# A two-layer mixture-of-experts decoder trunk: the last lot of experts taken apart by expert and by column

## The diff under test

It does five things. The last lot of each layer also takes its experts one by one as their weights land, with a few matmuls on idle data between them. Its down weights come by columns of all four experts: the left 512 columns, then two quarters of 256, and each piece is multiplied, copied and added to h by itself. The branch on the rounds stands ahead of the last two lots. Rows 2p and 2p+1 of a down matrix go to partition p, so that a partition's piece is one run of 8 KB in the other lots; the activations are turned to match. The rows of u are stored in another order, so that the two copies of the gathered tokens are contiguous; in the first lot the transposes of each half wait for its own copy, the turning of the combine weights follows the first expert, and the idle matmuls ahead of the gather are more (10 for 6, and 4 more behind the rank matmuls).

```diff
-                A.plan(("expert", l, i), RING_ORDER[i % ARENA], 2)
+                A.plan(("expert", l, i), RING_ORDER[i % ARENA], 2 if i < ITEMS - 2 else LOT)
-            nc.scalar.activation(by_depth(1), bank[3][:, :].rearrange("s (d k) -> s d k", k=KD),
-                                 ACT.Copy).then_inc(q.xt1_ready, 1)
+            nc.scalar.activation(xt_half(1), bank[3][:, :], ACT.Copy).then_inc(q.xt1_ready, 1)
...
+        def by_expert(q, g):
+            return q in main and g in (0, LOTS - 1)
+        def by_column(q, g):
+            return q in main and g == LOTS - 1
...
         def pe_turn_tokens(pe, q, it):
-            pe.wait_ge(q.xt0_ready, it + 1)
-            pe.wait_ge(q.xt1_ready, it + 1)
             for hf in range(2):
+                pe.wait_ge((q.xt0_ready, q.xt1_ready)[hf], it + 1)
...
+        def pe_split_experts(pe, q, g, it):
             for e in range(LOT):
+                if g and e >= 2:
+                    pe.wait_ge(q.added, (it - 1) * 4 + 2 * q.pieces + (e + 1))
+                q.landed(pe, g, e, it)
+                w = q.weights(g, e).rearrange("p (w k f) -> p k w f", w=2, k=KD)
                 for k in range(KD):
+                    if e == 0 and k % 4 == 0:
+                        pe.wait_ge(q.x_ready, it * 2 + k // 4 + 1)
                     cg = SLOTS * (k % 4)
                     ins = mm_(bank[4 + e][cg:cg + SLOTS, :].rearrange("p (w f) -> p w f", w=2),
                               xg[:, k, e * SLOTS:(e + 1) * SLOTS], w[:, k], k < 4, k >= 4)
+                q.used(ins, g, e)
+                if e == 0 and g == 0:
+                    pe_turn_weights(pe, q, it)
+                if g and e < LOT - 1:
+                    keep_warm(6, bank[1])
...
+        def pe_columns(pe, q, g, it):
...
+            q.landed(pe, g, LOT, it)
+            down(bank[4], left).then_inc(q.y_done, 1)
+            pe.wait_ge(sem("third_quarter_landed"), 16 * LOT * (q.l + 1))
+            q.used(down(bank[5][:, 0:FE], right[:, 0]), g, LOT)
+            pe.wait_ge(q.w_ready, it + 1)
+            pe.wait_ge(q.y0_ready, it + q.pieces + 1)
+            pe_combine(pe, q, g, it, 0, HALF, False)
+            q.landed(pe, g, LOT + 1, it)
+            q.used(down(bank[2][:, 0:FE], right[:, 1]), g, LOT + 1)
+            pe.wait_ge(q.y1_ready, it + 1)
+            pe_combine(pe, q, g, it, HALF, HALF + FE, True)
+            pe.wait_ge(q.y0_ready, it + q.pieces + 2)
+            pe_combine(pe, q, g, it, HALF + FE, D, False)
...
-                        one = w_down[l, i:i + 1].rearrange("e (j p) d -> p (e j) d", p=P)
+                        one = w_down[l, i:i + 1].rearrange("e (p j) d -> p (e j d)", p=P)
...
-                    nc.scalar.activation(u[:, tt, :], h[:, tt, :], ACT.Copy, scale=st[:, 4 + tt:5 + tt])\
+                    nc.scalar.activation(u[:, tt, :].rearrange("p (k d) -> p d k", k=KD),
+                                         h[:, tt, :].rearrange("p (d k) -> p d k", k=KD), ACT.Copy,
+                                         scale=st[:, 4 + tt:5 + tt])\
...
-                keep_warm(6, bank[7])
+                keep_warm(10, bank[7])
...
                 B.written(ins, ("rank", l))
-                for b in range(8):
+                keep_warm(4, bank[7])
+                for b in range(1, 8):
                     pe.wait_ge(B.free[b], upto[l][b])
-                pe_lots(pe, main[l], LOTS * l, range(LOTS - 1))
+                pe_lots(pe, main[l], LOTS * l, range(LOTS - 2))
```

More of the change, by code:

```diff
@@ L371, in trunk @@
                 B.plan(("route", l, tt), tt)
-            B.plan(("rank", l), 2)
+            B.plan(("rank", l), 0)
             upto.append(list(B.uses))
@@ L383, in __init__ @@
                 self.name, self.l = name, l
+                self.pieces = l if name == "moe" else 0
                 self.sel_built = sem(f"{name}_sel_built")
@@ L497, in in1_read, with xt_half @@
             B.release(ins, ("in1", i))
-        def by_depth(hf):
-            return xt.rearrange("s (k d) -> s d k", k=KD)[:, HD * hf:HD * (hf + 1), :]
+        def xt_half(hf):
+            return xt[:, hf * HALF:(hf + 1) * HALF]
         def act_tokens(act, q, it):
             act.wait_ge(q.x_moved, it * 4 + 2)
-            nc.scalar.activation(by_depth(1), bank[3][:, :].rearrange("s (d k) -> s d k", k=KD),
-                                 ACT.Copy).then_inc(q.xt1_ready, 1)
+            nc.scalar.activation(xt_half(1), bank[3][:, :], ACT.Copy).then_inc(q.xt1_ready, 1)
         def act_lots(act, q, it0, some):
@@ L513, in act_lots, with sums, split_lots @@
                 act_lot(act, q, g, it0 + g)
+        def by_expert(q, g):
+            return q in main and g in (0, LOTS - 1)
+        def by_column(q, g):
+            return q in main and g == LOTS - 1
+        def sums(tt, a):
+            return bank[3 * tt] if a > HALF else bank[6 + tt]
+        def split_lots(q, g):
+            return 2 * q.l + (g > 0)
         def act_lot(act, q, g, it):
-            if q in main and g == 0:
+            if by_expert(q, g):
                 for e in range(LOT):
-                    A.spent(act, q.key(0, e))
+                    A.spent(act, q.key(g, e))
                     nc.scalar.activation(part[e], bank[4 + e][:, :], ACT.Copy).then_inc(sem("part_ready"), 1)
-                act.wait_ge(sem("summed"), q.l + 1)
+                act.wait_ge(sem("summed"), split_lots(q, g) + 1)
             else:
@@ L527, in act_lot @@
             nc.scalar.activation(ys[:, 0, :], bank[4][:, :], ACT.Copy).then_inc(q.y0_ready, 1)
+            if by_column(q, g):
+                A.spent(act, q.key(g, LOT + 1))
+                nc.scalar.activation(ys[:, 1, FE:], bank[2][:, 0:FE], ACT.Copy).then_inc(q.y0_ready, 1)
         def route(dve, V, l, step):
@@ L596, in route, with count_rounds @@
             for i in range(2):
-                marked(rank, i, lambda tt: src[:, tt * EXPERTS:(tt + 1) * EXPERTS])
+                ins = marked(rank, i, lambda tt: src[:, tt * EXPERTS:(tt + 1) * EXPERTS])
+            step(dve, ins)
+        def count_rounds(dve, V, l, step):
+            src = B.read(dve, ("rank", l))
             ins = V.tensor_reduce(st[:, 14:15], src[:, TT * EXPERTS:(TT + 1) * EXPERTS], AX.X, ALU.max)
@@ L600, in route @@
             B.taken(dve, ("rank", l))
-        def count_rounds(dve, V, l, step):
             step(dve, V.tensor_scalar(rn[:, 0:ROUNDS - 1], c("limits"), st[:, 14:15], None, ALU.is_lt))
@@ L657, in dve_tokens, with weights_turned @@
             dve.wait_ge(q.x_moved, it * 4 + 1)
-            V.tensor_copy(by_depth(0), bank[2][:, :].rearrange("s (d k) -> s d k", k=KD)).then_inc(q.xt0_ready, 1)
+            V.tensor_copy(xt_half(0), bank[2][:, :]).then_inc(q.xt0_ready, 1)
         def dve_turned(dve, V, q, g, it):
             gain = par[:, PAR[f"gffn{q.l}"][0]:PAR[f"gffn{q.l}"][1]]
-            dve.wait_ge(q.w_turned, it + 1)
-            V.tensor_copy(wT[:, g % 2, :], bank[1][:, T:2 * T]).then_inc(q.w_ready, 1)
+            def weights_turned():
+                dve.wait_ge(q.w_turned, it + 1)
+                V.tensor_copy(wT[:, g % 2, :], bank[1][:, T:2 * T]).then_inc(q.w_ready, 1)
+            late = q in main and g == 0
+            if not late:
+                weights_turned()
             for hf in range(2):
@@ L669, in dve_turned @@
                                 gain[:, ks].unsqueeze(2).broadcast_to([P, 4, P]), ALU.mult).then_inc(q.x_ready, 1)
+            if late:
+                weights_turned()
         def dve_lots(dve, V, q, it0, some):
@@ L689, in dve_lots @@
                     pick(dve, V, q, it + 2)
-                q.down_done(dve, g, it)
-                V.tensor_copy(ys[:, 1, :], bank[5][:, :]).then_inc(q.y1_ready, 1)
-                for hf in range(2):
+                if by_column(q, g):
+                    A.spent(dve, q.key(g, LOT))
+                    V.tensor_copy(ys[:, 1, 0:FE], bank[5][:, 0:FE]).then_inc(q.y1_ready, 1)
+                    cuts = ((0, HALF), (HALF, HALF + FE), (HALF + FE, D))
+                else:
+                    q.down_done(dve, g, it)
+                    V.tensor_copy(ys[:, 1, :], bank[5][:, :]).then_inc(q.y1_ready, 1)
+                    cuts = ((0, HALF), (HALF, D))
+                for i, (a, b) in enumerate(cuts):
                     for tt in range(TT):
-                        dve.wait_ge(q.combined, it * 4 + (2 * hf + tt + 1))
-                        dst = h[:, tt, hf * HALF:(hf + 1) * HALF]
-                        V.tensor_tensor(dst, dst, bank[6 + tt][:, :], ALU.add).then_inc(q.added, 1)
+                        dve.wait_ge(q.combined, it * 4 + 2 * q.pieces + (2 * i + tt + 1))
+                        dst = h[:, tt, a:b]
+                        V.tensor_tensor(dst, dst, sums(tt, a)[:, 0:b - a], ALU.add)\
+                         .then_inc(q.added, 1)
         def keep_warm(n, o):
@@ L714, in pe_tokens, with pe_turn_weights @@
                 ins.then_inc(q.x_moved, 1)
+        def pe_turn_weights(pe, q, it):
```

(87 more changed lines are left out.)

## The program it belongs to

```python
# d=1024, 256 tokens, 2 layers, 32 experts of width 256, 2 experts for each token, all float32
for layer in range(2):
    h = h + mixer(rms_norm(h, norm_mix[layer]))          # attention heads, output projection
    u = rms_norm(h, norm_ffn[layer])
    combine = route(u)                                   # (tokens, experts), two nonzeros in a row
    a = silu(u @ w_gate[e]) * (u @ w_up[e])              # for each expert e
    h = h + sum_e (a * combine[:, e]) @ w_down[e]
return rms_norm(h, norm_final)
```

## Where the time went without the edit

| what | value |
|---|---|
| median of 3 runs; lowest | 720.47 us; 717.9 us |
| the profiled execution: its time, its span | 719.93 us, 718.0 us |
| PE, DVE, ACT busy, of the span | 85%, 37%, 18% |
| chain that ended last, by engine | PE 55%, DMA 22%, SyncE's queue 15%, DVE 4% |
| read from memory | 239.01 MB, 339 GB/s over the span |
| DMA share, 125 to 185 us (first lots of layer 0) | 0.87 at 351 GB/s |
| DMA share, 360 to 477 us (mixer of layer 1) | 0.40; PE busy 113.62 of 117 us |
| strided copy of 512 columns out of PSUM, ACT L506, DVE L658 | 1057 ns, 1036 ns |
| contiguous copy of 512 columns out of PSUM, ACT L527, DVE L691 | 0.60 us, 0.69 us |

### Its profile

The page is one execution under the profiler, slowest core; times in us unless marked ns, Lnnn a source line. Parts: engine busy times, 40 slices in busy tenths (PEclk is TensorE's granted clock), DMA queues, the critical chain, the costliest instruction groups (busy, mean ns, idle before and its releaser), DMA issues.

```text
span 718.0 us, 8307 instructions
## 1 busy us (share of the span) xinstructions
PE 607.2 (85%) x3310; PEld 315.7 (44%) x3310; DVE 264.6 (37%) x744; ACT 127.4 (18%) x294; POOL 13.7 (2%) x16
## 2 busy tenths in 40 slices
PE   8999897999984967758999999996999885785954
PEld 6887545333431313212875874454433331331321
DVE  2547625355423315032211525426434450522304
ACT  2145503211100101001103323222210010100102
POOL 1310000000000000000000000000000000000000
PEclk9999998899998889889999999998999997988989
DMA  9996089599999999999974123197799999999991
GB/s 337 425 388 246 9 313 422 195 420 414 420 415 416 418 413 421 414 416 423 413 291 186 54 87 152 62 386 315 303 420 415 416 420 416 418 415 417 418 405 77
DMA packets 41663, 240.74 MB, mean 335 GB/s; under 512 B 3888, under 2 KB 4384, under 8 KB 23568
## 3 DMA queue, kind: packets, MB, share of 16 engines
q1 hardware_dynamic: 39296, 233.04, 79.8%
q0 software_dynamic: 1792, 6.62, 2.5%
q10 hardware_dynamic: 528, 0.44, 0.2%
HBM read 239.01 MB, written 4.51 MB: 339 GB/s over the span
## 4 chain that ended last, share of the span: by engine, by line
PE 55%; DMA 22%; SPq 15%; DVE 4%; issue 2%; ACT 1%; DVEq 0%; ACTq 0%
PE bank L1352 31%; PE bank L705 21%; DMA ring<-in_up 18%; SPq L817 8%; SPq L823 7%; DMA ring<-in_down 3%; DMA ring<-in_stream 1%; PE bank L1363 1%; PE bank L727 1%; PE bank L1543 1%; PE bank L1545 0%; PE bank L1544 0%; DVE uT L668 0%; DVE ring L1228 0%; DVE scratch L554 0%
## 5 line engine op out<-in xcount | busy, mean ns | idle before, releaser
L705 PE MATMUL bank<-ring,uT 128*32 128x512 f32 x1024 | 128.3, 655 | 75.0 <-DMA ring<-in_up 73.0
L705 PEld LDWEIGHTS bank<-ring,uT 128*32 128x32 f32 x1024 | 38.5, 119 | 162.0 <-issue 157.7
L1352 PE MATMUL bank<-uT,ring 128*128 128x256 f32 x400 | 89.6, 382 | 0.2
L1352 PEld LDWEIGHTS bank<-uT,ring 128*128 128x128 f32 x400 | 75.1, 190 | 11.7 <-issue 1.2
L680 DVE TENSOR_TENSOR silhs<-silhs,bank 128x256 f32<-128x256 f32 x16 | 6.7, 421 | 199.1 <-ACT silhs L523 199.1
L705 PE MATMUL bank<-u,sel 128*128 128x512 f32 x128 | 64.7, 653 | 5.2 <-DVE sel L643 5.2
L705 PE MATMUL bank<-uT,wT 128*128 128x512 f32 x128 | 63.0, 615 | 0.2
L705 PE MATMUL bank<-ring,hT 128*32 128x512 f32 x512 | 58.3, 595 | 1.5 <-DMA ring<-in_down 1.0
L1352 PE MATMUL bank<-ring,u 128*128 128x512 f32 x128 | 57.8, 600 | 0.0
L523 ACT ACTIVATE silhs<-bank 128x256 f32<-128x256 f32 x16 | 6.1, 383 | 257.9 <-PE bank L705 257.8
L696 DVE TENSOR_TENSOR h<-h,bank 128x512 f32<-128x512 f32 x64 | 44.0, 688 | 16.3 <-PE bank L705 16.3
(11 more groups left out here) (161 smaller groups left out, 537.0 us busy)
## 6 DMA issues: line engine op xcount, KB each, us to landing
ring<-in_gate SPq DMA_DIRECT2D x64, 1024.0 KB, 19.6
ring<-in_up SPq DMA_DIRECT2D x64, 1024.0 KB, 20.1
ring<-in_down SPq DMA_DIRECT2D x64, 1024.0 KB, 22.7
ring<-in_stream SPq DMA_DIRECT2D x12, 2048.0 KB, 26.9
bias_rows<-short_rows POOLq DMA_DIRECT2D x2, 1536.0 KB, 27.4
ring<-bias_rows POOLq DMA_DIRECT2D x2, 1024.0 KB, 16.1
h<-in_x SPq DMA_DIRECT2D x2, 512.0 KB, 4.8
ring<-in_stream SPq DMA_DIRECT2D x2, 512.0 KB, 7.7
```

The source lines that it names most:

```text
L705: return nc.tensor.matmul(o, lhsT, rhs, start=start, stop=stop, **kw)
L1352: return carry(nc.tensor.matmul(o, lhsT, rhs, start=start, stop=stop, **kw))
```

## Timing with the edit

New time over old: 0.9828, so faster.

The changed kernel takes 706.95 us (median) against 719.95 us: a ratio of 0.9828, 95% interval 0.9804 to 0.9851, or 13.0 us less. One of the four executions of the kernel before took 1037.14 us and is left out of the ratio; seven others, beside the experiments, have a median of 719.95 us too. The time is inside the range and short of the 18 us forecast, and at 1.7% the gain is of the class within 2%, which had a chance of 0.22. The profiled execution has a span of 704.5 us against 718.0 us.

The account below looks back on a forecast made before the run. The prediction took the weight stream, DMA full at 417 GB/s, as the bound. Front 4.3 us plus tail 4.8 us, in two layers, made 18 us, so 702 us, range 694 to 711.

Parts of the forecast that it names:

- the stream sets the pace: In the lots the DMA is full at 417 GB/s; experts end at resumption, plus bytes over rate, plus PE's remaining work.
- the front: First lot of each layer, around the gather: 2.7 us from the clock and 2 us from other changes, taken as 4.3 us.
- the middle: Stretch of each layer between the two ends of the weight stream: the change was to act hardly at all there.
- runs of 8 KB should not raise the rate: Down rows in the weight stream: longer runs should leave the rate, already the same for all matrices, unchanged.
- the tail: Last lot of each layer: about 4 us of work after the last down quarter, an end 4.8 us sooner.
- Rival forecast: Short column runs cost 5 us per layer, strided u writes 2 us, clock stays low: about 724 us; slower had 0.06.

## Afterwards

### Why the forecast of 702 us missed by 5 us in the last lot

The main cause of the 13.0 us is that the weight stream resumes sooner in the first lot of each layer: the first freed slot is loaded again 6.96 us after the token gather begins, for 11.64 us before in layer 1 and 11.78 us in layer 0, together 9.5 us. With the extra idle matmuls ahead of the gather taken back, the kernel took 712.3 us, 5.35 us more than the 706.95 us of the changed kernel. The time lies in the forecast range, but the outcome that was given 0.72, faster by over 2%, did not come.

- Forecast: the stream sets the pace, so a layer ends at resumption plus bytes over rate plus what PE does after the last weights. This held for the front and the middle. The DMA is full in the middle of both kernels (a share of 1.02 before, 1.01 after), and what the front gave was kept up to lot 6, the last lot but one.
- Forecast: the front saves 4.3 us in each layer, 2.7 us of it by the clock. This held: 4.82 us in layer 0 and 4.68 us in layer 1. The gather of layer 1 fell from 6.38 to 3.67 us, with the granted clock at 1.00 where it had been 0.52; without the extra matmuls it took 6.74 us at 0.54. Without them the slot was loaded again after 10.03 us, so they are worth 3.1 us in layer 1, and the other 1.6 us are the shorter chain behind the gather: the two copies went from 1.05 to 0.60 us and from 1.03 to 0.69 us, each half no longer waits for the other, and the combine weights are turned later. No run took these three apart. The Trainium skill, "TensorE: Matmul & The Clock Gate", Part 1, has the array at 1.2 GHz when it has been idle and at 2.4 GHz when busy. The two gather times, 6.74 and 3.67 us, agree with that.
- Forecast: runs of 8 KB should not raise the rate. Wrong, by a small term. The rate rose from 417 to 421 GB/s at about the same DMA share, the middle of the layers gave 1.42 and 1.14 us, and with the down rows loaded in runs of 4 KB again the kernel took 2.9 us more. The even rates before had been read as a limit, but every slice held the same mix of 8 KB and 4 KB runs.
- Forecast: the tail saves 4.8 us in each layer, because the activations are ready before the last quarter of the down weights, and only about 4 us of work follow it. This is the step that failed. From lot 6's up weights to the last addition layer 1 went from 50.01 to 49.55 us, and layer 0 from 50.03 to 49.94 us. The sum left out the idle matmuls between the last lot's experts: three times 2.79 us on PE, which in layer 1 waits for no load after it starts lot 6 at 647.27 us. The activations were ready at 688.6 us, when the stream had just ended, and 8.2 us of down products, combines and additions followed.
- The runs put sizes on this. With the last lot put back as it was, and the rest of the change kept, the kernel took 711.87 us; with the last lot changed but without its idle matmuls, 702.76 us. So beside the rest of the change the rework is worth 9.1 us in both layers, close to twice the 4.8 us, and the idle matmuls give 4.2 us of it back. Against the kernel before it is less: without the idle matmuls the stretch from lot 6's up weights to the last addition took 46.75 and 47.09 us, 3.3 and 2.9 us less, and the last up weights landed 1.2 us later in it.
- The idle matmuls are not useless: without them the last expert's products in layer 1 took 3.58 us for 1.92 us, at a granted clock of 0.53. They cost more than they save because the gaps they stand in held waits of 0, 0.77 and 3.05 us, for three times 2.79 us.
- That the sum missed by only 5 us is in part luck. The tail fell about 9 us short in the two layers together; the middle gave 2.6 us that were not forecast, and 0.8 us came ahead of layer 0's gather, whose start was 124.55 us in the changed kernel and 127.85 us in the one without the last lot's idle matmuls, which does not differ up to there.
- Rival forecast: short column runs, strided writes of u and a low clock take the gain back, 724 us. The first two happened off the path: the last 4 MB moved at about 360 GB/s while PE was later still, and the two activations that write u took 3.91 us for 2.19 us while the idle matmuls and the routing ran. The granted clock was 1.00 in the gather and in the last lot. The 724 us come out only if the low clock takes the whole of the front's 4.3 us; by the 2.7 us that hung on the clock it would be about 721 us.
- What stays open: the last up weights land 31.7 to 32.0 us after those of the lot before where PE waits for them in the changed kernels, against 30.4 and 30.5 us before. Run length of the down rows is not the reason, since the distance was 31.9 us with the old rows too; nor are the front's idle matmuls, since the kernel before with them alone had 30.2 and 30.4 us. The early branch and the shorter chain behind the gather were not tried alone.

### What to carry to other kernels

Where idle matmuls hold the clock up, put them only into time in which the engine would wait anyway, and count their duration as work of the path: ahead of this gather they were worth 5.35 us (2.8 us without the rest of the change), between the last experts they cost 4.2 us. When the tail of a streamed kernel is cut into pieces, sum the whole serial work from the last landing that gates it, with the engine's backlog from the lot before, not only what follows the last byte.

### What the runs showed of the hardware

In the stretch of the short down pieces (runs of 2 KB and 1 KB, 680 to 684 us of the changed kernel) the DMA share was 1.09 at 360 GB/s, for 1.01 at 421 GB/s in the steady stretch: about 26% more engine time for a byte. This was not on the path of the changed kernel, since PE was later than the stream. Doubling the run from 4 to 8 KB for a third of the bytes raised the rate by 1.0%, and with 4 KB again it fell back. The gather's eight instructions took 6.74 us at a granted clock of 0.54, after PE had idled for 2.48 us, and 3.67 us at 1.00, after an idle time of 0.67 us. Copying 512 columns out of PSUM took 1.05 us on ScalarE and 1.03 us on VectorE with a strided destination, and 0.60 and 0.69 us with a contiguous one.
